# Two mixture-of-experts layers on one core: more weight slots, filled during routing

**Profile.** The page is one execution under the profiler, slowest core; times in us unless marked ns, Lnnn a source line. Parts: engine busy times, 40 slices in busy tenths (PEclk is TensorE's granted clock), DMA queues, the critical chain, the costliest instruction groups (busy, mean ns, idle before and its releaser), DMA issues. The chain is left out here.

```text
span 2403.0 us, 23143 instructions
## 1 busy us (share of the span) xinstructions
PE 2041.2 (85%) x8502; PEld 1095.0 (46%) x8502; DVE 693.8 (29%) x1337; ACT 343.0 (14%) x634; POOL 63.0 (3%) x68
## 2 busy tenths in 40 slices
PE   6699898877776599999999999999997887777781
PEld 4466455544443356666555555444454322222220
DVE  3122363411211445555561222100052111111014
ACT  2121332100000223222220011000000000000000
POOL 0000000010000100000000000000001000000001
PEclk9897898889999799999999999999987999999996
DMA  9510030279998511111133111133028999999993
GB/s 272 137 57 0 6 130 9 71 292 419 419 415 345 170 53 55 55 56 52 29 86 105 60 60 70 35 91 84 0 114 305 416 427 426 426 427 427 427 416 121
DMA packets 183288, 454.59 MB, mean 189 GB/s; under 512 B 29655, under 2 KB 134615, under 8 KB 157004
## 3 DMA queue, kind: packets, MB, share of 16 engines
q1 hardware_dynamic: 175820, 437.95, 48.6%
q0 software_dynamic: 7424, 16.06, 1.8%
HBM read 430.52 MB, written 32.57 MB: 193 GB/s over the span
## 5 line engine op out<-in xcount | busy, mean ns | idle before, releaser
L799 PE MATMUL bank<-stream,work 128*64 128x256 f32 (+1 forms) x1088 | 389.5, 514 | 114.2 <-DMA stream<-in_w 68.2
L800 PE MATMUL bank<-stream,work 128*64 128x256 f32 (+1 forms) x1088 | 389.6, 514 | 0.0
L799 PEld LDWEIGHTS bank<-stream,work 128*64 128x64 f32 x1088 | 150.4, 143 | 332.0 <-issue 147.9
L932 PE MATMUL bank<-hT,stream 128*128 128x512 f32 x512 | 230.4, 593 | 1.7 <-DVE hT L455 1.7
L812 PE MATMUL bank<-stream,work 128*64 128x512 f32 x816 | 190.8, 617 | 46.2 <-DVE work L886 46.2
L883 DVE TENSOR_TENSOR work<-bank,work 64x256 f32<-64x256 f32 (+1 forms) x68 | 37.8, 555 | 471.4 <-ACT work L855 471.4
L1229 PE MATMUL bank<-hT,stream 128*128 128x512 f32 x384 | 167.8, 592 | 0.0
L800 PEld LDWEIGHTS bank<-stream,work 128*64 128x64 f32 x1088 | 150.4, 143 | 16.8 <-issue 13.8
L932 PEld LDWEIGHTS bank<-hT,stream 128*128 128x128 f32 x512 | 93.4, 190 | 99.9 <-issue 98.0
L812 PEld LDWEIGHTS bank<-stream,work 128*64 128x64 f32 x816 | 67.4, 141 | 146.5 <-issue 141.6
L855 ACT ACTIVATE work<-bank 64x256 f32<-64x256 f32 (+1 forms) x68 | 32.9, 484 | 585.4 <-PE bank L800 585.4
(11 more groups left out here) (255 smaller groups left out, 2278.9 us busy)
## 6 DMA issues: line engine op xcount, KB each, us to landing
stream<-in_w SPq DMA_DIRECT2D x102, 2048.0 KB, 21.0
stream<-in_w_in SPq DMA_DIRECT2D x68, 512.0 KB, 4.1
stream<-in_w_gate SPq DMA_DIRECT2D x34, 1024.0 KB, 9.0
stream<-in_w_up SPq DMA_DIRECT2D x34, 1024.0 KB, 12.5
stream<-in_w_down SPq DMA_DIRECT2D x34, 1024.0 KB, 11.0
y_rows<-work SPq DMA_DIRECT2D x136, 128.0 KB, 9.2
stream<-in_w_in SPq DMA_DIRECT2D x16, 1024.0 KB, 5.3
stream<-in_w_out SPq DMA_DIRECT2D x2, 4096.0 KB, 13.6
```

Source lines behind the costliest of these rows:

```text
L799: pe.matmul(bank[2 + s][other:other + 64, 0:m.ff], tokens, m.wg[s][:, k, :], start=k == 0, stop=k == KD - 1)
L800: last = pe.matmul(bank[2 + s][mine:mine + 64, 0:m.ff], tokens, m.wu[s][:, k, :], start=k == 0, stop=k == KD - 1)
L932: last = pe.matmul(bank[4 + c % 2][:, :], w_hg[:, c, k, :], hT[:, k, :], start=k == 0, stop=k == KD - 1)
```

**Old kernel.**

| | us |
|---|---|
| median of 3 runs | 2396.24 (2395.7 to 2410.86) |
| profiled execution, own time | 2404.78 |
| span of its trace | 2403.0 |
| TensorE busy | 2041.2 (85%) |
| VectorE busy | 693.8 (29%) |
| ScalarE busy | 343.0 (14%) |
| loads of layer 2's expert weights on the chain of waits | 13% of the span |

**Reference program.**

```python
def expert_block(xs, e):                    # the same in both layers
    return (silu(xs @ w1[e]) * (xs @ w3[e])) @ w2[e]

g_logits = x @ w_group + b_group            # 4 groups, the best one is taken
e_logits = (x @ w_router + b_router)        # 8 experts in the group, the best two
y[token] = sum(weight * expert_block(x[token], expert) for its two experts)

# layer 1: x = rmsnorm(x + y); layer 2: x = layer_norm(alpha * x + y)
```

**Patch.** Layer 1 gets four weight slots (experts 0 to 3 are loaded before its loop, each reload is two pairs ahead). The loads of the next stage's first weights, five of 512 KB, go from before that loop to after it. Layer 2 gets a third slot, in buffers that are free until the end of the loop; it holds expert 2 and is used once, after which the loop runs on two slots whose order alternates. `w_out_2` goes to another address, so that expert 0 can be loaded when the merge is done, and experts 1 and 2 behind the stores of the normed rows. Layer 2's routing constants get their own place and are loaded once more, in the mixing stage. The list is cleared in the first stage, and loaded by ScalarE's queue instead of SyncE's.

```diff
+                slots = ((in_stream(16384), in_stream(0), in_stream(6144), (stream[:, 12288:16384], flat(m.rows))) if layer == 1 else
+                         (in_stream(0), in_stream(12288), (flat(m.yg), flat(hT))))
...
+            def slots(m, i, q, b, early):
+                if m.layer == 1:
+                    return (2 * b, q + 1), (2 * b + 1, q + 1)
+                if early is not None:
+                    return (((0, 1), (1, 1)), ((2, 1), (0, 2)))[early]
+                return (1, i), (0, i + 1)
...
         def route_act(act, m):
             act.wait_ge(exp_in, m.past + 1)
             act.activation(m.ex[:, :, :], m.ex[:, :, :], ACT.Exp).then_inc(exp_out, 1)
+            list_act(act, m)
...
-        def list_sp(sp, m):
-            sp.wait_ge(listed, 32 * NT * (m.past + 1))
-            sp.dma_start(m.list_i, m.list_dram.rearrange("(e s) a -> s (e a)", s=P),
+        def list_act(act, m):
+            act.wait_ge(listed, 32 * NT * (m.past + 1))
+            act.dma_start(m.list_i, m.list_dram.rearrange("(e s) a -> s (e a)", s=P),
                          allow_slow_non_contiguous=True).then_inc(list_in, 16)
...
         def experts_sp(sp, m):
+            ahead = 2 if m.layer == 1 else 1
+            def reload(i, moves):
+                for s, e, slot in moves:
+                    e = e()
                     sp.wait_ge(m.gu_done, i * 2 + s + 1)
-                    load_gate_up(sp, m, e, s)
+                    load_gate_up(sp, m, e, slot)
+                for s, e, slot in moves:
+                    e = e()
                     sp.wait_ge(m.d_done, i * 2 + s + 1)
-                    load_down(sp, m, e, s)
+                    load_down(sp, m, e, slot)
...
+            def body(i, q, b, early, last):
+                places = [slot for slot, _ in m.slots(i, q, b, early)]
+                if m.layer == 2 and early == 0:
+                    reload(i, [(0, lambda: 3, 0), (1, lambda: 4, 1)])
+                elif m.layer == 2 and early == 1:
+                    reload(i, [(1, lambda: 5, 0)])
+                elif last or ahead == 2 and not early and q is PAIRS_MAIN // 2 - 1:
+                    next_spare(i, places)
                 else:
-                    reload(i, lambda s: i * 2 + 2 + s)
+                    reload(i, [(s, lambda s=s: (i + ahead) * 2 + s, slot) for s, slot in enumerate(places)])
                 store(i)
...
             load_expert(sp, moe1, 0, 0)
             load_expert(sp, moe1, 1, 1)
             for i in range(NT):
                 sp.wait_ge(normed, 2 * NT + i + 1)
                 sp.dma_start(moe1.x_dram[i * P:(i + 1) * P, :], moe1.x_rows[:, i, :]).then_inc(x_out[i], 16)
+            for e in (2, 3):
+                load_expert(sp, moe1, e, e)
...
+            experts_sp(sp, moe1)
             for c in range(5):
                 load_hg(0, c)
-            clear_list(sp, moe1)
-            list_sp(sp, moe1)
-            experts_sp(sp, moe1)
             sp.wait_ge(mixed, NT)
...
-            sp.wait_ge(wo_done, 4 * NT)
+            sp.wait_ge(m_done, 4 * KD)
             load_expert(sp, moe2, 0, 0)
-            sp.wait_ge(x1_ready, 4 * NT)
+            for i in range(NT):
+                sp.wait_ge(ln_ready, i + 1)
+                sp.dma_start(moe2.x_dram[i * P:(i + 1) * P, :], xres[:, i, :]).then_inc(x_out[i], 16)
+            load_expert(sp, moe2, 1, 1)
+            load_gate_up(sp, moe2, 2, 2)
+            sp.wait_ge(lg_done, 2)
+            load_down(sp, moe2, 2, 2)
             for c, g in enumerate(("ln2_g_2", "ln2_b_2")):
                 sp.dma_start(moe2.rows[:, c, :], A[g].partition_broadcast(P).rearrange("p a n -> p (a n)")).then_inc(ln_in, 16)
-            for i in range(NT):
-                sp.wait_ge(ln_ready, i + 1)
-                sp.dma_start(moe2.x_dram[i * P:(i + 1) * P, :], xres[:, i, :]).then_inc(x_out[i], 16)
-            clear_list(sp, moe2)
-            sp.wait_ge(routed, 4)
-            load_expert(sp, moe2, 1, 1)
-            list_sp(sp, moe2)
             experts_sp(sp, moe2)
```

More of the change, by code:

```diff
@@ L1 @@
 from contextlib import ExitStack
+import itertools
 import numpy as np
@@ L236, in build @@
         ones = sb("ones", [P, P])
-        before = stream[:, 22528:22656]
-        route = stream[:, 23168:23168 + LOGITS + EXPERTS + BLOCKS_PER_EXPERT - 1 + SPARE + SLOTS]
+        ROUTE = LOGITS + EXPERTS + BLOCKS_PER_EXPERT - 1 + SPARE + SLOTS
         token = sb("token", [P, NT], I32)
-        w_r1 = stream[:, 22784:22784 + KD * LOGITS].rearrange("p (k n) -> p k n", k=KD)
-        b_r1 = stream[:, 23072:23072 + LOGITS]
         g_row = stream[:, 23552:24576]
@@ L480, in build, with __init__ @@
         class Moe:
-            def __init__(m, layer, ff, weights, slot_at, smalls, pool_at):
+            def __init__(m, layer, ff, weights, smalls, pool_at):
                 m.layer, m.ff, m.fc = layer, ff, ff // P
                 m.w_gate, m.w_up, m.w_down = (A[w] for w in weights)
[L486 to L490, removed]
+                m.before = smalls[:, 0:P]
+                m.route = smalls[:, P:P + ROUTE]
+                m.w_r = smalls[:, P + ROUTE:P + ROUTE + KD * LOGITS].rearrange("p (k n) -> p k n", k=KD)
+                m.b_r = smalls[:, P + ROUTE + KD * LOGITS:P + ROUTE + (KD + 1) * LOGITS]
+                m.r_key, m.r_gkey, m.r_first, m.r_limit, m.r_block, m.r_place = (
+                    m.route[:, a:b] for a, b in itertools.pairwise(
+                        (0, EXPERTS, LOGITS, LOGITS + EXPERTS, ROUTE - SLOTS - SPARE, ROUTE - SLOTS, ROUTE)))
                 at = pool_at
@@ L535, in __init__ @@
                                "xt_done xt_ready gu_done sg_ready h_ready ht_done ht_ready d_done y_ready".split())
-                m.xg_in, m.gu_in, m.y_out = ([sem(f"{n}{i}_{layer}") for i in range(2)] for n in ("xg_in", "gu_in", "y_out"))
-                m.down_in = x_in[2 * layer - 2:2 * layer]
-                m.past = layer - 1
-        moe1 = Moe(1, 256, ("w_gate", "w_up", "w_down"), (16384, 0), (w_r1, b_r1), 0)
+                m.xg_in, m.y_out = ([sem(f"{n}{i}_{layer}") for i in range(2)] for n in ("xg_in", "y_out"))
+                m.gu_in = ((gains_in, 128), (bias_in, 48), (w_pair_in, 48 * PAIRS), (w_up_in, 48 * PAIRS)) if layer == 1 else [
+                    (hg_in[c], 16 * G_HEADS) for c in range(3)]
+                m.down_in = [(x_in[i], 16) for i in range(NT)] if layer == 1 else [
+                    (hg_in[3], 16 * G_HEADS), (hg_in[4], 16 * G_HEADS), (ret_in[0], 16 * R_HEADS)]
+                m.past = layer - 1
+            def slots(m, i, q, b, early):
[4 more added lines that the diff above has]
+                return (1, i), (0, i + 1)
+        moe1 = Moe(1, 256, ("w_gate", "w_up", "w_down"), stream[:, 22528:22528 + 608], 0)
         moe1.gain = gains[:, 2, :]
-        moe2 = Moe(2, 512, ("w1_2", "w3_2", "w2_2"), (0, 12288), (w_r1, b_r1), 0)
+        moe2 = Moe(2, 512, ("w1_2", "w3_2", "w2_2"), work[:, 18848:18848 + 608], 0)
         moe2.gain = None
[L544 to L549, removed]
         def route_pe(pe, m):
@@ L553, in route_pe @@
             end = (NT + 1) * EXPERTS
-            pe.matmul(bank[1][:, 0:end], before[:, :], m.aa.rearrange("p a b -> p (a b)"), start=True, stop=False)
+            pe.matmul(bank[1][:, 0:end], m.before, m.aa.rearrange("p a b -> p (a b)"), start=True, stop=False)
             for j in range(1, NT + 1):
@@ L628, in route_dve @@
             step(dve.tensor_tensor(m.t1, m.t1, rank, ALU.add))
-            step(dve.tensor_tensor(m.t1, m.t1, rows(r_first, EXPERTS), ALU.add))
+            step(dve.tensor_tensor(m.t1, m.t1, rows(m.r_first, EXPERTS), ALU.add))
             for c, a in enumerate((m.a1, m.a2)):
@@ L673, in clear_spare_rows, with load_gate_up, load_down, load_expert @@
                          ).then_inc(cleared, 16)
[L675 to L682, removed]
-            load_gate_up(sp, m, e, s)
-            load_down(sp, m, e, s)
-        def turns(eng, body):
[L688 to L692, removed]
+        def load_gate_up(sp, m, e, slot):
+            for there, w in ((m.wg[slot], m.w_gate), (m.wu[slot], m.w_up)):
+                sp.dma_start(there, w[bass.ds(e, 1)].rearrange("a (p k) f -> (a p) k f", k=KD)).then_inc(m.gu_in[slot][0], 16)
+        def load_down(sp, m, e, slot):
+            sp.dma_start(m.wd[slot], m.w_down[bass.ds(e, 1)].rearrange("a (p c) n -> (a p) c n", c=m.fc)).then_inc(
+                m.down_in[slot][0], 16)
+        def load_expert(sp, m, e, slot):
+            load_gate_up(sp, m, e, slot)
+            load_down(sp, m, e, slot)
+        def turns(eng, body):
+            body(0, 0, 0, 0, False)
+            body(1, 0, 1, 1, False)
+            with eng.Fori(0, PAIRS_MAIN // 2 - 2) as j:
+                body(j * 2 + 2, j + 1, 0, None, False)
+                body(j * 2 + 3, j + 1, 1, None, False)
+            body(PAIRS_MAIN - 2, PAIRS_MAIN // 2 - 1, 0, None, False)
+            body(PAIRS_MAIN - 1, PAIRS_MAIN // 2 - 1, 1, None, True)
```

(93 more changed lines are left out.)

54 lines of the change are left out of this document (30 added, 24 removed).

**Outcome.** Run time went down by 0.74%.

| | before | after |
|---|---|---|
| median of 13 runs each, us | 2407.61 (2391.42 to 2411.12) | 2382.13 (2375.48 to 2395.91) |
| ratio of after to before | | 0.9926, 95% interval 0.9903 to 0.9948 |
| profiled execution, own time, us | 2404.78 | 2395.01 |
| span of its trace, us | 2403.0 | 2393.2 |

The change takes 0.74% off, between 0.52 and 0.97%: 18 us of 2407.61, with 12.5 and 23 us as bounds. The medians alone differ by 25.5 us, but single runs of one kernel scatter by some 20 us and gather in two groups. Of the 13 runs before, five lie at 2391 to 2396 us and eight at 2407 to 2411 us, so their median is one of the upper group; 21 later runs of the same kernel have their median at 2391.04 us. The ratio with its interval is therefore used here. The two traces, one of each kernel, differ by 9.8 us. What goes with the scatter in the traces is shown at the end.

A forecast was written before the change was run, and what follows sets the result against it. The prediction took the DMA engines to bound both expert loops. It summed 15 us for layer 1, less 2 us for the moved loads, plus 13 us for layer 2: 26 us, so 2370 us, range 2359 to 2386.

The forecast's parts named there:

- 13 us for this loop: Layer 2's loop: one more expert in place, 14.7 us, less 2 us for gaps, gives 13 us.
- both loops run at the rate of the DMA: Both expert loops run on the DMA engines: layer 1 at 419 GB/s, layer 2 at 427 GB/s.
- a byte not fetched inside the loop is time off the end: Both expert loops: each weight byte fetched before the loop shortens it; no size of its own.
- two experts of layer 1 loaded ahead of its loop: Layer 1's loop: starts with two further experts in place, 6.29 MB at 419 GB/s, 15 us gained.
- The five loads for the next stage: Behind layer 1's loop: 2.6 MB run into the gather of the outputs, 2 us taken off the gain.
- Layer 2 starts with one expert more in place: Layer 2's loop: one more expert there at the first reload, 6.29 MB at 427 GB/s, 14.7 us.
- 2 us for gaps: Layer 2's pairs 1 and 2: third slot used once, gaps of 2 to 3 us may take back 2 us.
- the earlier token list: Layer 2: list no longer behind expert 1, pair 1's tokens some 8 us sooner; only keeps the DMA fed.
- The way to a slower kernel: Layer 1's stores behind weight loads in one queue: 3 us for each of 16 pairs, 2418 us; slower by over 1%: 0.06.

**Why the prediction was close in layer 2 and wrong in layer 1.**

The forecast was 26 us, to 2370 us, and most likely a gain of over 1%. Measured were 0.74% or 18 us. The time, 2382.13 us, lies in the range of 2359 to 2386 us, but the sum had a term that was not there, and that the time lies in the range owes something to luck. Without that term the same sum gives 2385 us, just inside the range, and a median of this kernel moves by more than 15 us from one set of runs to the next (2407.61 and 2391.04 us before the change).

**The main cause of the gain: layer 2's weights are fetched before its loop.** The whole gain comes from there. Layer 2's loop, cut in the traces from the first scatter of its token list to the first gather of its outputs, went from 549.4 to 533.5 us, and with layer 1 put back on its two slots and layer 2 left as changed the kernel still took 0.9936 of the time before. The prediction had 13 us for this loop and 15.9 were measured. That both loops run at the rate of the DMA held: 419 GB/s before and after in layer 1, 427 and 426 in layer 2. What does not follow from it is the prediction's sentence that a byte not fetched inside the loop is time off the end.

**The step that failed: two experts of layer 1 loaded ahead of its loop are worth 6.29 MB / 419 GB/s = 15 us.** The transfer did become 15 us shorter: from 740 us on the DMA moved 12.7 MB before and 6.2 MB after. But layer 1's loop took 305.9 us before and 309.3, 305.0 and 305.7 us with four slots. What came in its place is a wait for a store. There is one output buffer. With four slots the queue that loads the weights holds up to two pairs of them, and a pair's output store, issued in that same queue, lands only behind them. So the next output could be copied only about when the weights of the pair behind it had landed: ScalarE waited 196.6 us in 14 copies for a store, VectorE 170.2 us in 13; in the kernel before neither waited for one. In the middle of the loop this cost nothing, as the loads set the pace there. At the end it took all the gain: pair 15's copy came at 758.78 us, against 759.65 us before, and the spare pair's tokens stand behind it. The wait also left TensorE idle for 11.6 us and its clock at 0.50 when the last pair began, which made that pair 3.9 us longer than before in this trace. With layer 1's stores moved to ScalarE's queue and nothing else of weight changed the loop took 291.1 us, against 305.0 us for the same kernel with them on SyncE's, and the ratio to before went from 0.9930 to 0.9868, on four runs. The prediction saw this queue, but as a cost to each of 16 pairs (48 us) and as a way to a slower kernel; it was not weighed as what it is, a limit at the end of the loop that cancels the gain and no more.

The Trainium skill, in "DMA: Bandwidth & Descriptors", section "Queues, rings and completion order", says that SyncE and ScalarE each own one row of rings on the same 16 DMA engines, that descriptors of a ring are consumed in order, and that an engine goes round between the rows it has work for. The runs agree: a store landed in 6.4 us from the other queue and in 12.8 us from the one with the weights. The section "Issuing engines are not separate DMA queues" of the same page says that issuing on several engines only saves the sequencer's issue time. That is so for the rate, 419 GB/s with the stores on SyncE's queue and 420 on ScalarE's; for the time of a small transfer that something waits for, the measurement says otherwise, 13.9 us of loop.

**The five loads for the next stage, moved behind layer 1's loop, cost 2 us at the gather of its outputs.** Right: 9.8 us from the first gather to the first sum before, 11.8 after, 10.1 with these loads issued later.

**Layer 2 starts with one expert more in place, 14.7 us, less 2 us for gaps.** By the traces mis-sized twice, and the errors nearly cancel, so that 13 us came near 15.9 is luck. The gaps were foreseen in pairs 1 and 2, and they came, but as 6.9 us without transfer, not 2. With layer 2's third weight slot taken out, so that only two experts were in place, its loop took 539.8 us, with it 528.8 to 533.5: 6 to 11 us. By the whole times it is 17 us, give or take 9, so its size stays open; the 14.7 are not excluded. On the other side, the earlier token list was taken to do no more than keep the DMA fed (pair 1's tokens were asked for 7 us sooner behind the scatter, 20.5 for 27.5 us, where the prediction had 8), and the earlier loading of expert 1 had no term of its own. In the kernel before at most 4.9 of expert 1's 6.29 MB had moved 20 us behind the first scatter, in the second half of that at 233 GB/s with a busy share of 0.99, and the first down reload came at 48.3 us; with experts 0 and 1 in place early, and no third slot, it came at 32.8 us. This part is worth 9.6 us by the traces. By estimate 3.3 us of it are the rest of expert 1 (1.4 MB at 427 GB/s) and 4 us a better fed DMA from 20 to 100 us (1.7 MB more moved); 2 us are not placed.

**The way to a slower kernel, 3 us more for each of 16 pairs and 2418 us,** did not come: the waits came, and were some 14 us each, but in the middle of layer 1's loop they ran beside the loads, which moved 418 to 421 GB/s from 536 to 736 us.

**What to carry to other kernels.**

In this kernel bytes taken out of a transfer-bound loop shortened it only where the chain at its end moved forward too: ask what the last iteration waits for besides its weights, and where that stands in the queue. Deeper prefetch lengthened the queue for everything issued behind it (a store landed after 13.0 us instead of 9.2); a small store that frees a single buffer should then go through another queue. A second output buffer may do as well, which was not tried. And one block more in place than the consumer can use at the start was paid back in part as an idle DMA a little later: read the gap from how soon the next slot is free.

**What the runs showed of the hardware.**

In the six traces the largest difference that no edit explains goes with TensorE's granted clock in the first attention stage. The five kernels with the change or parts of it have the same program there, and yet their traces differ. Windows of one stretch, first of the kernel before, then of the one with layer 1 on two slots (the clock is again the third value from the end):

```profile
210.00:240.00 30.00, 30.00 (x101) 21.19 (x101) 5.91 (x19) 5.41 (x17) 0.00 (x0) 0.64 0.00 0
```

```profile
210.00:240.00 30.00, 27.55 (x108) 16.79 (x107) 4.62 (x27) 8.43 (x27) 0.00 (x0) 0.99 0.00 0
```

TensorE is busy in both, and had been for 59.2 of the 60 us from 120 to 180 us at a clock of 1.00. But it is granted 0.64 of its speed on the mean in the one (part of the time the lower level, 1.2 GHz, the rest 2.4) and 0.99 in the other; in the 30 us before it was 0.79 and 1.00. The first list scatter comes at 475.6 to 476.3 us in the three traces with 0.64 (the kernels before and after, and the one with its stores on ScalarE's queue) and at 463.0 to 463.6 us in the three with 0.99 or 1.00. That is some 12.6 us, two thirds of what this change gained. A second such place lies between the layers: 0.86 in one 30 us stretch of the kernel with its stores on ScalarE's queue, 0.85 in the one without the third slot, and 1.00 in the same stretch of the four others. The time between the layers was 1025.5 and 1026.1 us in the two, and 1021.2 to 1022.0 us in the four. The kernel with its stores on ScalarE's queue, then the kernel before:

```profile
1226.50:1256.50 30.00, 28.58 (x72) 15.00 (x72) 14.58 (x18) 6.18 (x8) 0.00 (x0) 0.86 0.37 118
```

```profile
1242.00:1272.00 30.00, 28.58 (x90) 16.67 (x89) 14.58 (x18) 6.18 (x8) 0.00 (x0) 1.00 0.37 121
```

What tips the clock at these two places is open; no run here was made for it. For effects of 10 us in this kernel, cuts at events inside the trace say more than the totals.
